# Ten projection units moved from the first tile's mixing stage into its gather stage

**Trace summary.** The page is one execution under the profiler, slowest core; times in us unless marked ns, Lnnn a source line. Parts: engine busy times, 40 slices in busy tenths (PEclk is TensorE's granted clock), DMA queues, the critical chain, the costliest instruction groups (busy, mean ns, idle before and its releaser), DMA issues. The chain is left out here.

```text
span 3512.4 us, 34475 instructions
## 1 busy us (share of the span) xinstructions
PE 2125.4 (61%) x9905; PEld 1065.6 (30%) x9905; DVE 2148.5 (61%) x6670; ACT 380.0 (11%) x697; POOL 2103.6 (60%) x2079
## 2 busy tenths in 40 slices
PE   6899977676656747554756465647664333433455
PEld 4665746424325324221412141214221000100111
DVE  4343177776686788567856885688667655545400
ACT  2232123111011011001100110011001000000000
POOL 1000025675653667677767776777677777777675
PEclk9999989777777768775877687857785565566677
DMA  8513237997976989999999999999999999999998
GB/s 275 168 53 113 66 134 241 363 369 280 384 281 210 370 321 407 405 407 394 401 406 404 384 403 407 401 383 388 409 409 393 402 403 409 394 409 409 380 406 331
DMA packets 400102, 1191.73 MB, mean 339 GB/s; under 512 B 54737, under 2 KB 122658, under 8 KB 397986
## 3 DMA queue, kind: packets, MB, share of 16 engines
q0 software_dynamic: 294912, 1073.87, 78.6%
q1 hardware_dynamic: 39970, 75.66, 5.9%
q10 hardware_dynamic: 65024, 39.89, 3.8%
HBM read 1168.27 MB, written 21.00 MB: 339 GB/s over the span
## 5 line engine op out<-in xcount | busy, mean ns | idle before, releaser
L948 POOL DMA_INDIRECT U<-in_expert_u,eidx x1024 | 1054.3, 1030 | 486.4 <-issue 279.2
L1330 PE MATMUL bank<-V,ZH 128*32 128x512 f32 x3712 | 715.6, 911 | 975.2 <-DMA V<-in_expert_v,eidxT 952.9
L2094 DVE CUSTOM_DVE_ANT_0 U<-U,h1c 128x512 f32<-128x512 f32 x1368 | 875.4, 690 | 545.0 <-DMA U<-in_expert_u,eidx 514.7
L956 POOL DMA_INDIRECT V<-in_expert_v,eidxT x832 | 847.6, 1019 | 325.6 <-issue 232.6
L1330 PEld LDWEIGHTS bank<-V,ZH 128*32 128x32 f32 x3712 | 142.6, 144 | 1445.6 <-issue 1444.8
L2083 DVE CUSTOM_DVE_ANT_0 U<-U,h1c 128x1024 f32<-128x1024 f32 x256 | 303.6, 1224 | 59.1 <-DMA U<-in_expert_u,eidx 43.5
L304 PE MATMUL bank<-V,U 128*128 128x387 f32 (+2 forms) x1056 | 319.2, 463 | 10.7 <-PEq L302 10.5
L978 POOL COPY eidx<-eidx_n 128x128 uint32<-128x128 uint32 x8 | 3.2, 404 | 447.7 <-POOLq L977 447.7
L304 PEld LDWEIGHTS bank<-V,U 128*128 128x128 f32 x1056 | 203.3, 195 | 116.7 <-issue 21.5
L1135 PE MATMUL bank<-wq,arena 128*128 128x512 f32 x400 | 188.0, 618 | 8.9 <-PEq L1258 8.9
L366 DVE SCALAR_TENSOR_TENSOR U<-bank,U 128x384 f32<-128x384 f32 (+3 forms) x108 | 61.8, 573 | 121.1 <-DVEq L361 110.5
(11 more groups left out here) (301 smaller groups left out, 2658.3 us busy)
## 6 DMA issues: line engine op xcount, KB each, us to landing
arena<-in_w_out SPq DMA_DIRECT2D x56, 512.0 KB, 6.7
U<-in_w_in ACTq DMA_DIRECT2D x36, 512.0 KB, 3.7
U<-in_expert_u,eidx POOLq DMA_INDIRECT x1024, 9.6
V<-in_expert_v,eidxT POOLq DMA_INDIRECT x928
raw<-proj_dram SPq DMA_DIRECT2D x8, 1344.0 KB, 29.6
wq<-in_w_query SPq DMA_DIRECT2D x4, 2048.0 KB, 17.3
proj_dram<-U ACTq DMA_DIRECT2D x42, 192.0 KB, 1.9
arena<-w_dram SPq DMA_DIRECT2D x6, 1024.0 KB, 7.9
```

Source lines behind the costliest of these rows:

```text
L948: pool.indirect_dma_start(U[:, c % NU, :], None, expert_u[0], rows(ap=eidx[:, e, c:c + 1], axis=0)).then_inc(g_u[c % NU], 16)
L956: pool.indirect_dma_start(V[:, c % NV, :], None, expert_v[0], rows(ap=eidxT[:, e, token:token + 1], axis=0)).then_inc(g_v[c % NV // 2], 16)
L1330: last = nc.tensor.matmul(acc_ps[NSTEP * j:NSTEP * j + NSTEP, 512 * n:512 * n + 512], Zb[:, at - i:at - i + NSTEP], buf[j][:, 512 * n:512 ...
L2094: ins = nc.vector.tensor_tensor_reduce(out=U[:, c % NU, lo:lo + D // 2], in0=U[:, c % NU, lo:lo + D // 2], in1=rows[:, lo:lo + D // 2], sc ...
```

**Old kernel.**

| what | value |
|---|---|
| median of 3 runs | 3512.7 us |
| the profiled execution, its own time | 3514.23 us |
| its span | 3512.4 us |
| TensorE matmul busy | 2125.4 us (61%) |
| VectorE busy | 2148.5 us (61%) |
| GpSimd busy | 2103.6 us (60%) |
| ScalarE busy | 380.0 us (11%) |
| moved by DMA | 1191.73 MB, mean 339 GB/s |
| first U gather issued (end of tile 0's top-k) | 496.9 us |
| TensorE, VectorE busy in 280 to 320 us | 40.00, 12.95 us |
| DMA busy share, 280 to 320 us and 680 to 720 us | 0.25 and 0.99 |

**Computes.**

```python
h = layer_norm(x, ln_in_g, ln_in_b)
# mixing_sublayer
proj = jnp.einsum('bsd,de->bse', h, w_in)
a_q, a_k, a_v, b_qkv, b_z, b_a, b_b = jnp.split(proj, IN_SPLITS, axis=-1)
y_a = window_attention(...)
b_qkv = causal_conv_silu(b_qkv, conv_w)
o_b = gated_delta_rule(...)
y_b = gated_rmsnorm(o_b, b_z..., b_norm_w)     # multiplies by silu(z)
mix = jnp.einsum('bse,ed->bsd', jnp.concatenate([y_a, y_b], axis=-1), w_out)
h = layer_norm(DN_ALPHA * h + mix, ln1_g, ln1_b)
# peer_sublayer, in blocks of 128 tokens: expert and gates come from two levels of top-k
u = jnp.take(expert_u, et, axis=0)
act = jax.nn.gelu(jnp.einsum('tkd,td->tk', u, xt), approximate=False) * gt
ffn = jnp.einsum('tk,tkd->td', act, jnp.take(expert_v, et, axis=0))
h = layer_norm(DN_ALPHA * h + ffn, ln2_g, ln2_b)
```

**Modification.** Units of chunks without convolution are no longer made for part 2 (tokens 640 to 1023) beside tile 0's pieces. Those ten units run in slots 18 to 27 of tile 0's U gather stage, one a slot, on TensorE and ScalarE. Their weights are loaded a second time (10 loads of 512 KB), into columns 0 to 383 of the V ring, which hold tokens 0 to 383 of hT; the outputs go through columns 384 to 511 and from there to DRAM, and the fold's buffer moves to columns 512 to 639. Pieces 3 to 9, 11, 12 and 16 of tile 0 have one unit less behind them. The V ring is given to the gather in slot 28, by ScalarE, once the last store has landed (before: in slot 17, by TensorE), and the load of tile 3's projection waits for the same point.

```diff
@@ -97,13 +97,17 @@
 CONVS = range(6, 18)
 NCHUNK = 22
 PARTS = [(0, 256), (256, 384), (640, 384)]
-LATER = list(CONVS) + [c for c in range(NCHUNK) if c not in CONVS]
-LOADS = list(range(NCHUNK)) + LATER
-UNITS = [(c, c, 0) for c in range(NCHUNK)] + [(NCHUNK + i, c, p) for i, c in enumerate(LATER) for p in (1, 2)]
+PLAIN = [c for c in range(NCHUNK) if c not in CONVS]
+LOADS = list(range(NCHUNK)) + list(CONVS) + PLAIN
+UNITS = ([(c, c, 0) for c in range(NCHUNK)] + [(NCHUNK + i, c, p) for i, c in enumerate(CONVS) for p in (1, 2)]
+         + [(NCHUNK + len(CONVS) + i, c, 1) for i, c in enumerate(PLAIN)])
+LATE_SLOT = 18
 AHEAD = 2
 BESIDE = [1] * 23 + [0] * 8 + [1] * 11 + [0] * 8
 for _n in (1, 2, 10, 13, 14, 15, 20, 21):
     BESIDE[_n] += 1
+for _n in (3, 4, 5, 6, 7, 8, 9, 11, 12, 16):
+    BESIDE[_n] -= 1
 ARENA = 8192
 LN_EPS = 1e-5
 NORM_EPS = 1e-6
@@ -222,6 +226,8 @@
         obuf = U[:, 5, 0:768].rearrange("p (b n) -> p b n", b=2)
         cw = U[:, 4, 768:768 + TAPS * NCONV + 1]
         hT = V
+        late_wbuf = V[:, :, 0:384].rearrange("p k (b n) -> p b k n", n=P)
+        late_obuf = [V[:, 3 * u:3 * u + 3, 384:512] for u in range(2)]
 
         p_w = [sem(f"p_w{u}") for u in range(4)]
         p_ps = [sem(f"p_ps{u}") for u in range(2)]
@@ -280,15 +286,14 @@
             c, p = UNITS[v][1:]
             return TAPS - 1 if c in CONVS and p else 0
 
-        def columns_of(load):
-
-            c = LOADS[load]
+        def columns_of(c):
+
             if c < NCQ:
                 return [(64 * half, w_in_v[:, :, 64 * c + 256 * half:64 * c + 256 * half + 64]) for half in range(2)]
             return [(0, w_in_v[:, :, P * c:P * c + P])]
 
         def load_weights(act, load):
-            for at, src in columns_of(load):
+            for at, src in columns_of(LOADS[load]):
                 act.dma_start(wbuf[:, load % 4, :, at:at + src.shape[2]], src).then_inc(p_w[load % 4], 16)
 
         def pe_unit(pe, v):
@@ -296,8 +301,8 @@
             lo, n = PARTS[p]
             past = before(v)
             if p < 2:
-                pe.wait_ge(p_w[load % 4], 16 * len(columns_of(load)))
-                pe.sem_inc(p_w[load % 4], -16 * len(columns_of(load)))
+                pe.wait_ge(p_w[load % 4], 16 * len(columns_of(c)))
+                pe.sem_inc(p_w[load % 4], -16 * len(columns_of(c)))
             pe.wait_ge(p_psfree[v % 2], 1)
             pe.sem_inc(p_psfree[v % 2], -1)
             for k in range(KD):
@@ -320,7 +325,7 @@
             u = v % 2
             act.wait_ge(p_ps[u], 1)
             act.sem_inc(p_ps[u], -1)
-            if p != 1 and load + 4 < len(LOADS):
+            if (p != 1 or c not in CONVS) and load + 4 < len(LOADS):
                 load_weights(act, load + 4)
             if c in CONVS:
                 i = c - CONVS[0] + (TAPS - 1) * NCONV
@@ -368,6 +373,49 @@
                 dve.sem_inc(s_dve, -1)
             dve.sem_inc(p_conv[u], 1)
             dve.sem_inc(p_psfree[u], 1)
+
+        def late_weights(act, i):
+
+            for at, src in columns_of(PLAIN[i]):
+                act.dma_start(late_wbuf[:, i % 3, :, at:at + src.shape[2]], src).then_inc(p_w[i % 3], 16)
+
+        def late_pe(pe, i):
+
+            c, u = PLAIN[i], i % 2
+            lo, n = PARTS[2]
+            pe.wait_ge(p_w[i % 3], 16 * len(columns_of(c)))
+            pe.sem_inc(p_w[i % 3], -16 * len(columns_of(c)))
+            pe.wait_ge(p_psfree[u], 1)
+            pe.sem_inc(p_psfree[u], -1)
+            for k in range(KD):
+                last = nc.tensor.matmul(unit_ps[u][:, 0:n], late_wbuf[:, i % 3, k, :], hT[:, k, lo:lo + n],
+                                        start=k == 0, stop=k == KD - 1)
+            last.then_inc(p_ps[u], 1)
+
+        def late_act(act, i, norm_w):
+
+            c, u = PLAIN[i], i % 2
+            lo, n = PARTS[2]
+            ps = unit_ps[u][:, 0:n].rearrange("p (k n) -> p k n", n=P)
+            act.wait_ge(p_ps[u], 1)
+            act.sem_inc(p_ps[u], -1)
+            if i + 3 < len(PLAIN):
+                late_weights(act, i + 3)
+            if i >= 2:
+                act.wait_ge(p_stored[u], 16)
+                act.sem_inc(p_stored[u], -16)
+            if c < CONVS[0]:
+                nc.scalar.copy(late_obuf[u], ps).then_inc(s_act, 1)
+            else:
+                nc.scalar.activation(late_obuf[u], ps, ACT.Silu).then_inc(s_act, 1)
+                act.wait_ge(s_act, 1)
+                act.sem_inc(s_act, -1)
+                nc.scalar.activation(late_obuf[u], late_obuf[u], ACT.Copy, scale=norm_w).then_inc(s_act, 1)
+            act.wait_ge(s_act, 1)
+            act.sem_inc(s_act, -1)
+            act.sem_inc(p_psfree[u], 1)
+            dst = ak_dram[:, CHUNK + lo:CHUNK + lo + n] if c == NCQ else proj_dram[:, c - (c > NCQ), lo:lo + n]
+            act.dma_start(dst.rearrange("p (k n) -> p k n", n=P), late_obuf[u]).then_inc(p_stored[u], 16)
 
         with nc.Block() as block:
             @block.sync
@@ -725,7 +773,8 @@
         dots = sb("dots", [P, 2, SLOTS], c=b)
         actT = sb("actT", [P, P], c=b)
         gl = actT
-        turned_query = V[:, 4, :].rearrange("p (b k n) -> p b k n", b=2, n=P)
+        turned_query = V[:, :, 512:640].rearrange("p (b k) n -> p b k n", b=2)
+        norm_w = dots[:, 1, 0:1]
         st2 = stb
 
         b0 = banks[0]
@@ -924,7 +973,7 @@
                     sp.sem_inc(t_stored, -16)
 
                 for t in range(4):
-                    if t == 2:
+                    if t >= 2:
                         sp.wait_ge(b_projected, 1)
                         sp.sem_inc(b_projected, -1)
                     loads(t)
@@ -1395,9 +1444,11 @@
                     elif s == FOLD_SLOT + 4 * PH // FOLDS:
                         pe.wait_ge(w_yfree, 1)
                         pe.sem_inc(w_yfree, -1)
-                        pe.sem_inc(g_vfree[0], 1)
-                        pe.sem_inc(g_vfree[1], 1)
                         pe.sem_inc(s_folded, 2)
+                    if LATE_SLOT <= s < LATE_SLOT + len(PLAIN):
+                        late_pe(pe, s - LATE_SLOT)
+                pe.wait_ge(p_psfree[0], 1)
+                pe.wait_ge(p_psfree[1], 1)
                 seed()
                 for s in range(VSEG):
                     weighted(0, s, True)
@@ -1532,7 +1583,7 @@
                 def fold_in(u):
                     act.wait_ge(w_x, 1)
                     act.sem_inc(w_x, -1)
-                    nc.scalar.copy(turned_query[:, u % 2, :, :].rearrange("p k n -> p (k n)"), acc_ps[:, 0:512]).then_inc(w_xc, 1)
+                    nc.scalar.copy(turned_query[:, u % 2, :, :], acc_ps[:, 0:512].rearrange("p (k n) -> p k n", n=P)).then_inc(w_xc, 1)
 
                 def keep():
 
@@ -1628,8 +1679,13 @@
                             act.wait_ge(p_stored[u], 16)
                             act.sem_inc(p_stored[u], -16)
                         act.sem_inc(b_projected, 1)
+                        nc.scalar.copy(norm_w, cw[:, NTAP:NTAP + 1]).then_inc(s_act, 1)
+                        act.wait_ge(s_act, 1)
+                        act.sem_inc(s_act, -1)
                         for k in range(NU // 2):
                             act.sem_inc(g_ufree[k], 1)
+                        for i in range(3):
+                            late_weights(act, i)
                 for s in range(USEG):
                     at(SCALAR_AT, 2 * s, 1)
                     at(SCALAR_AT, 2 * s + 1, 1)
@@ -1643,6 +1699,15 @@
                         act.wait_ge(s_folded, 1)
                         act.sem_inc(s_folded, -1)
                         keep()
+                    if LATE_SLOT <= s < LATE_SLOT + len(PLAIN):
+                        late_act(act, s - LATE_SLOT, norm_w)
+                    elif s == LATE_SLOT + len(PLAIN):
+                        for u in range(2):
+                            act.wait_ge(p_stored[u], 16)
+                            act.sem_inc(p_stored[u], -16)
+                        act.sem_inc(g_vfree[0], 1)
+                        act.sem_inc(g_vfree[1], 1)
+                        act.sem_inc(b_projected, 1)
                 act.wait_ge(g_zero, 1)
                 act.sem_inc(g_zero, -1)
                 weights(False)
```

**After the run.** New time over old: 1.0069, so slower.

The changed kernel takes 3534.9 us (median of 8 runs) against 3512.5 us (8 runs of the kernel before beside them): ratio 1.0069, 95% interval 1.0058 to 1.008. It is 22 us slower. The profiled execution has a span of 3530.3 us against 3512.4, so 18 us of it can be looked for in the traces.

The account below looks back on a forecast made before the run. The prediction took TensorE to set the pace in tile 0's mixing and DMA to be nearly full (0.99) in the gather stage. 32 us won earlier and 18 us paid back gave 3512.7 - 32 + 18 = 3499 us, range 3479 to 3518.

Parts of the forecast that it names:

- TensorE sets the pace in tile 0's mixing: Tile 0's mixing: TensorE busy 40.00 of 40 us, VectorE 12.95, DMA share 0.25; a unit costs TensorE 5.37 us.
- a unit between two levels is worth 2.4 us, not 5.4: Tile 0's inverse: without the unit the next level starts about 2.4 us earlier; pieces 3 to 9 give 17 us.
- The first gather starts 32 us earlier: Before the gather stage: 17 us behind pieces 3 to 9 plus 15 us behind pieces 11, 12 and 16.
- The late products cost 13 us: Gather stage, TensorE: seven units in slots 18 to 24 cost 3 us; three in slots 25 to 27 delay gates 10 us.
- Reloads and stores cost 5 us: Gather stage, DMA share 0.99: 5.2 MB reloaded and 2 MB stored are 20 us of transfers, partly hidden; 5 us put.
- The V ring comes free in slot 28: End of the gather stage: ring free close to when the V gather asks, inside the same 10 us.
- The way to the other side: Gather stage: late weights make units hold TensorE, ScalarE and tile 1's chain; V gather over 40 us late, 3523 us; slower 0.18.
- The sum: Whole kernel: 3512.7 - 32 + 18 = 3499 us, range 3479 to 3518; chance of faster 0.57.

**Why the prediction was wrong.**

**The main cause.** The ten units moved won 23.1 us ahead of the gather stage, and the stage then lost 40.0 us: 14.4 for the units' products, 8.6 for their copies, stores and first weight loads, and 17.0, the largest part, because ScalarE issued seven reloads of weights there. With the reloads left out the kernel took 3514.7 us instead of 3534.9 (stretch from first gather to gates 271.6 us instead of 288.6), 0.12% above the kernel before. What the reloads do is hold ScalarE: its issues took 10.50, 4.86, 3.95, 13.31 and 9.36 us, where they take 0.38 us without reloads. Behind them on ScalarE stand the copies that free PSUM and the square root for VectorE's layer norm; VectorE stood 18.62 us for that root, and the gathers stood with it.

With three of the reloads issued by ScalarE into columns that nobody reads, the kernel took 3531.1 us (ratio 1.0052); with the same three issued by SyncE, 3517.3 (1.0003). So it isn't their bytes, and not TensorE's wait for the data alone, but who issues them. Two limits stand. In the run with SyncE the reloads came up to 19 us later and tile 2's load 24 us later; that load moved back by itself brought the kernel from 1.0069 to 1.0033 only, with long issues still there. And two things hang on the issuer that no run separated: the issues that hold ScalarE, and ScalarE's own stores, which landed up to 32.6 us after their issue with the reloads in front and within 9.4 us with the reloads on SyncE. That the reloads fill ScalarE's queue, and that this is what holds the next issue, is inferred: without reloads ScalarE's issue took 0.38 us even while SyncE was held for 19.13 by its own.

**TensorE sets the pace in tile 0's mixing, and a unit between two levels is worth 2.4 us, not 5.4.** Right: routing began 30.3 us earlier, against 32 forecast for the ten units. From the first to the fifth of the inverse's level products the kernel before took 41.4 us (220.29 to 261.69) and the changed one 31.4 (213.14 to 244.58), so the four units between them were worth 2.5 us each.

**The first gather starts 32 us earlier.** Too much: 23.1 us. Seven of the 30.3 us were given back beside the top-k, where the eleven remaining units took 63.8 us instead of 56.8. The prediction took that part as unchanged. But taking ten units out shifted all units behind them, and one with a convolution now stood beside the top-k. VectorE took its taps first, so its second list began 20.0 us behind the first and not 10.5, and TensorE waited 3.96 us for it. The other 3 us are the granted clock, 0.50 for 5.2 us right behind that wait and 1.00 before it. With the first stage put back as it was, the eleven units took 56.8 us again.

**The late products cost 13 us: 3 for seven in holes, and 10 for three in front of the routing.** The sum was about right, by two misses that cancel. Without products and reloads the stretch was 257.2 us, with the products 271.6: 14.4 us. Piece 22, the step ahead of tile 1's routing, moved from 214.2 us after the first gather (690.63 - 476.40) to 222.9 (696.61 - 473.68), so the seven cost 8.7 us and not 3, and the last three 5.7 and not 10.

**Reloads and stores cost 5 us.** This is the step that failed. It priced 7.2 MB by bandwidth, 20 us, and took most as hidden. Measured were 17.0 us for the seven reloads alone, and 8.6 us for copies, stores and first loads together, 25.6 us in all. The term missing was the time for which an issue holds its engine and what stands behind it. The trace of the kernel before had a row that shows it: a 96 KB load issued by SyncE right behind one of 1344 KB held SyncE for 20.31 us.

```profile
675.84 0.56 SPq L896 DMA_DIRECT2D raw<-proj_dram  x1
676.45 20.31 SPq L897 DMA_DIRECT2D akt<-ak_dram  x1
```

No copy and no root stood behind it there, since SyncE computes nothing; on ScalarE they do. The busy DMA has its part in it: from 640 to 690 us, while ScalarE's issues were long, the changed kernel's DMA moved 388 GB/s. The time was lost all the same in the order of ScalarE's instructions, and the DMA then ran dry (192 GB/s in 690 to 700 us).

**The V ring comes free in slot 28, inside the same 10 us.** It came late: the first V gather was issued at 756.82 us instead of 737.57, and GpSimd had stood 10.83 us for it. It cost little on top, since the difference to the kernel before was 16.9 us at the gates and 17.9 at the end.

**The way to the other side: weights land late in the full DMA and each late unit holds the chain, 3523 us.** This came near: TensorE did wait 5.70 and 10.12 us for the weights of two late units, which landed 28.8 and 34.0 us after their issue, and the second of these waits stood in the chain to VectorE's root. But in the run where nobody read the reloads those waits were gone and 14 of the 20 us stayed. What the waits add on top is 0.17%, inside the intervals of the two ratios, and stays open, as does the share of the four reloads that this run left out.

**The sum.** At the turning of the gates: -23.1 (first stage) + 14.4 (products) + 8.6 (copies, stores, first loads) + 17.0 (reloads) = +16.9 us, which is 762.38 - 745.51. The forecast was -32 + 13 + 5 = -14. Of the 31 us between the two, 20.6 are the reloads and stores, 8.9 the first stage and 1.4 the products. The measured terms come from single traces, in which the first gather moves by a few us.

The Trainium skill says in "DMA: Bandwidth & Descriptors", section "Issuing engines are not separate DMA queues", that DMAs of several issuing engines run on the same 16 DMA engines, so that spreading them saves only the sequencer's time to issue, "usually small relative to the DMA itself". In this case that time wasn't small: four DMAs (three weight blocks) held SyncE for 18.89 us and landed 17.3 to 26.2 us after their issue, and moving them off ScalarE brought the kernel from 3531.1 to 3517.3 us.

**What to carry to other kernels.**

Before a DMA is put on an engine that also computes, look in the timeline at how long the issues of that engine (or of SyncE under a like load) take, not only at how long the transfers take; then ask who waits for the next instruction of that engine. Give transfers in many small pieces to an engine for which nobody waits. A busy stage has holes only in its own order: the products of seven units moved the piece behind them by 8.7 us, although TensorE had idled 13.94 us right ahead of that piece. And where work is taken out of a list, look at what moves up into each place: one unit with a convolution, moved beside the top-k, gave back 7 of 30 us.

**What the runs showed of the hardware.**

An issue isn't a fixed cost. On ScalarE it took 0.34 to 0.39 us for most stores, and 3.95 to 13.31 us once weight loads in 256- and 512-byte pieces stood in front of it, while gathers kept the DMA busy. On SyncE 20.31 us were seen behind a load of 1344 KB. The engine is held for that time: the copy behind a reload issued at 653.86 us, which took 4.86, started at 658.76.

TensorE's granted clock was 1.00 up to a wait of 3.96 us, 0.50 for 5.2 us behind it (429.67 to 434.90), and 1.00 again in 440 to 450 us.

Small pieces also moved more slowly in the DMA engines. The traffic of the changed kernel between 480 and 770 us by queue, with packets, MB, and share of 16 engines' time:

```profile
q0 software_dynamic: 19259, 70.15, 67.5%
q10 hardware_dynamic: 14950, 7.31, 8.9%
```

Over 290 us these shares make 358 GB/s for the gathers (q0) and 283 GB/s for ScalarE's DMAs (q10). The latter are the late weights and stores in small pieces, and one store of 1024 KB of folded query weights in large ones.
